# Dilated attention: score tiles of a head pair with matmuls that alternate between the halves of the rows

## The edit

A score tile now holds both heads of a pair, one head in each of its two banks, and four blocks for each head, all of one kind: own block (u = 0) or previous block (u = 1). Its matmuls alternate between the heads, that is between rows 0 to 63 and 64 to 127, and between the two banks. There are two such slots (banks 0 to 3) instead of three, and four accumulator banks (4 to 7), two for a window. The stride-16 value matmuls of a window are issued for both heads in a row, and a semaphore of their own tells that they have read PT16. The reciprocals and the scaling of a window's two heads follow one another. The matmuls stay the same in size and number, and the exponentials and masks cover the same columns, in 172 tiles instead of 176 (all of dilation 4 in the first window is one tile).

```diff
--- before.py
+++ after.py
@@ -46,50 +46,30 @@
 
 
     out = []
-
-    def add(**kw):
-        kw["q"] = len(out)
-        kw["width"] = 128 * sum(r[2] for r in kw["runs"])
-        out.append(kw)
-
     for n16 in range(2):
-        for hh in range(2):
-            def keys(n, r):
-                return slice(2048 * n + r, 2048 * (n + 1), 16)
-
-            if n16 == 0:
-                for j in range(2):
-                    add(d=16, hh=hh, n16=0, j=j, runs=[("L", 0, 8)],
-                        blk=[(keys(0, 8 * j + i), keys(0, 8 * j + i), i) for i in range(8)])
-            else:
-                for j in range(4):
-                    add(d=16, hh=hh, n16=1, j=j, runs=[("L", 0, 4), ("U", 4, 4)],
-                        blk=[(keys(1, 4 * j + i), keys(1, 4 * j + i), i) for i in range(4)]
-                        + [(keys(0, 4 * j + i), keys(1, 4 * j + i), 4 + i) for i in range(4)])
+        def tok(n, r):
+            return slice(2048 * n + r, 2048 * (n + 1), 16)
+
+        for u in range(n16 + 1):
+            for j in range(4):
+                out.append(dict(d=16, u=u, j=j, n16=n16,
+                                blk=[(tok(n16 - u, 4 * j + i), tok(n16, 4 * j + i), None, None) for i in range(4)]))
         for w in range(4 * n16, 4 * n16 + 4):
-            for hh in range(2):
+            for u in range(2):
                 blk = []
                 for b in range(4):
                     n = 4 * w + b
-                    sl = slice(128 * n, 128 * (n + 1))
-                    blk.append((sl, sl, b, n, slice(128 * b, 128 * (b + 1))))
-                up = [b for b in range(4) if 4 * w + b]
-                for i, b in enumerate(up):
-                    n = 4 * w + b
-                    blk.append((slice(128 * (n - 1), 128 * n), slice(128 * n, 128 * (n + 1)), 4 + i, n - 1,
-                                slice(128 * b, 128 * (b + 1))))
-                add(d=1, hh=hh, w=w, runs=[("L", 0, 4), ("U", 4, len(up))], blk=blk)
+                    if n >= u:
+                        blk.append((slice(128 * (n - u), 128 * (n - u + 1)), slice(128 * n, 128 * (n + 1)), n - u,
+                                    slice(128 * b, 128 * (b + 1))))
+                out.append(dict(d=1, u=u, w=w, n16=n16, blk=blk))
+            for u in range(2 if w else 1):
                 blk = []
                 for r in range(4):
-                    sl = slice(512 * w + r, 512 * (w + 1), 4)
-                    blk.append((sl, sl, r, 4 * w + r, slice(r, 512, 4)))
-                runs = [("L", 0, 4)]
-                if w:
-                    runs.append(("U", 4, 4))
-                    for r in range(4):
-                        blk.append((slice(512 * (w - 1) + r, 512 * w, 4), slice(512 * w + r, 512 * (w + 1), 4), 4 + r,
-                                    4 * (w - 1) + r, slice(r, 512, 4)))
-                add(d=4, hh=hh, w=w, runs=runs, blk=blk)
+                    blk.append((slice(512 * (w - u) + r, 512 * (w - u + 1), 4), slice(512 * w + r, 512 * (w + 1), 4),
+                                4 * (w - u) + r, slice(r, 512, 4)))
+                out.append(dict(d=4, u=u, w=w, n16=n16, blk=blk))
+            out[-1]["last"] = True
     return out
 
 
@@ -175,7 +155,7 @@
     VB = [{d: sb("VB%d_%d" % (d, i), [128, 97, 64], BF16, 114 * KB + 37248 * i + 12416 * k)
            for k, d in enumerate((1, 4, 16))} for i in range(2)]
     PT16 = sb("PT16", [128, 2, 32, 128], BF16, 187 * KB)
-    PT = [sb("PT%d" % i, [128, 8, 128], BF16, 203 * KB + 2 * KB * i) for i in range(NPT)]
+    PT = [sb("PT%d" % i, [128, 2, 4, 128], BF16, 203 * KB + 2 * KB * i) for i in range(NPT)]
     rc = [sb("rc%d" % i, [128, 512], F32, 213 * KB + 2 * KB * i) for i in range(2)]
 
     t0 = 82 * KB
@@ -220,7 +200,7 @@
     s_ones = sem("vb_ones")
     s_vb = [[sem("vb_in%d_%d" % (i, j)) for j in range(4)] for i in range(2)]
     s_sc, s_exp, s_mk, s_pv = (sem(n) for n in ("scored", "exped", "masked", "pv_done"))
-    s_acc, s_rc, s_norm = (sem(n) for n in ("acc_done", "recip_done", "attn_done"))
+    s_acc, s_rc, s_norm, s_d16 = (sem(n) for n in ("acc_done", "recip_done", "attn_done", "d16_used"))
 
     s_lnp = sem("lnp_in")
     s_cw, s_cb, s_halo0 = (sem(n) for n in ("cw_in", "cb_in", "halo_zero"))
@@ -254,19 +234,20 @@
 
         g = G[q % NG]
         if g["d"] == 16:
-            if g["n16"] == 0:
-                return PT16[:, g["hh"], 8 * g["j"]:8 * g["j"] + 8, :]
-            return PT16[:, g["hh"], :, :].rearrange("p (u b) c -> p u b c", u=2)[:, :, 4 * g["j"]:4 * g["j"] + 4, :]
-        return PT[PTN[q] % NPT][:, 0:g["width"] // 128, :]
-
-
-    PTN, ACC = {}, {}
+            b = 16 * g["u"] + 4 * g["j"]
+            return PT16[:, :, b:b + 4, :]
+        return PT[PTN[q] % NPT][:, :, 0:len(g["blk"]), :]
+
+
+    PTN, PVN, WIN = {}, {}, {}
     for q in range(4 * NG):
         g = G[q % NG]
         if g["d"] != 16:
             PTN[q] = len(PTN)
-            if g["d"] == 4:
-                ACC[q] = len(ACC)
+            if "last" in g:
+                WIN[q] = len(WIN)
+            else:
+                PVN[q] = len(PVN)
     PTQ = {n: q for q, n in PTN.items()}
 
 
@@ -383,13 +364,15 @@
 
         def qk(q):
             g = G[q % NG]
-            hp, po = q // NG, 64 * g["hh"]
-            if q >= 3:
-                pe.wait_ge(s_exp, q - 2)
-            for b in g["blk"]:
-                pos = b[2]
-                ins = pe.matmul(ps[:, 2 * (q % 3) + pos // 4, 128 * (pos % 4):128 * (pos % 4 + 1)],
-                                lhsT=KT[po:po + 64, hp, b[0]], rhs=CC[po:po + 64, hp, b[1]], start=True, stop=True)
+            hp = q // NG
+            if q >= 2:
+                pe.wait_ge(s_exp, q - 1)
+            for i, b in enumerate(g["blk"]):
+
+                for hh in range(2):
+                    po = 64 * hh
+                    ins = pe.matmul(ps[:, 2 * (q % 2) + hh, 128 * i:128 * (i + 1)], lhsT=KT[po:po + 64, hp, b[0]],
+                                    rhs=CC[po:po + 64, hp, b[1]], start=True, stop=True)
             ins.then_inc(s_sc, 1)
 
         def values(hp, d, blk, hh):
@@ -404,33 +387,37 @@
 
         def pv(q):
             g = G[q % NG]
-            hp, hh = q // NG, g["hh"]
+            hp = q // NG
             if g["d"] == 16:
                 return
-            w = g["w"]
-            n16 = w // 4
-            acc = ACC[q if g["d"] == 4 else q + 1]
-            bank = 6 + acc % 2
-            if g["d"] == 1:
-                if hh == 0:
-                    vb_wait(hp, w)
-                    if w == 0:
-                        pe.wait_ge(s_ones, 6)
-                if acc >= 2:
-                    pe.wait_ge(s_norm, acc - 1)
+            w, n16 = g["w"], g["n16"]
+            win = 8 * hp + w
+            bank = 4 + 2 * (win % 2)
+            if g["d"] == 1 and g["u"] == 0:
+                vb_wait(hp, w)
+                if w == 0:
+                    pe.wait_ge(s_ones, 6)
+                if win >= 2:
+                    pe.wait_ge(s_norm, 2 * (win - 1))
                 pe.wait_ge(s_mk, q)
-                for r in range(16):
-                    for u in range(n16 + 1):
-                        pe.matmul(ps[:, bank, r:512:16], lhsT=values(hp, 16, 16 * (n16 - u) + r, hh),
-                                  rhs=PT16[:, hh, 16 * u + r, 32 * (w % 4):32 * (w % 4 + 1)], start=(r == 0 and u == 0),
-                                  stop=False, skip_group_check=True)
+                for hh in range(2):
+                    for r in range(16):
+                        for u in range(n16 + 1):
+                            ins = pe.matmul(ps[:, bank + hh, r:512:16], lhsT=values(hp, 16, 16 * (n16 - u) + r, hh),
+                                            rhs=PT16[:, hh, 16 * u + r, 32 * (w % 4):32 * (w % 4 + 1)],
+                                            start=(r == 0 and u == 0), stop=False, skip_group_check=True)
+                ins.then_inc(s_d16, 1)
             pe.wait_ge(s_mk, q + 1)
             pt = PT[PTN[q] % NPT]
-            for i, (ksl, qsl, pos, vb, cols) in enumerate(g["blk"]):
-                fin = g["d"] == 4 and i == len(g["blk"]) - 1
-                ins = pe.matmul(ps[:, bank, cols], lhsT=values(hp, g["d"], vb, hh), rhs=pt[:, pos, :], start=False,
-                                stop=fin, skip_group_check=True)
-            ins.then_inc(s_acc if g["d"] == 4 else s_pv, 1)
+            for hh in range(2):
+                for i, (ksl, qsl, vb, cols) in enumerate(g["blk"]):
+                    fin = "last" in g and i == len(g["blk"]) - 1
+                    ins = pe.matmul(ps[:, bank + hh, cols], lhsT=values(hp, g["d"], vb, hh), rhs=pt[:, hh, i, :], start=False,
+                                    stop=fin, skip_group_check=True)
+                    if fin:
+                        ins.then_inc(s_acc, 1)
+            if "last" not in g:
+                ins.then_inc(s_pv, 1)
 
         LA = 2
         for q in range(LA):
@@ -629,34 +616,34 @@
             act.wait_ge(s_sc, q + 1)
```

(71 more changed lines are left out.)

## The computation

```python
def _dilated_branch(q, k, v, window, dilation):
    b, s, h, dh = q.shape
    d = dilation
    w = window // d                      # 128 for all three branches
    ...
    qb = sub(q).reshape(b, nb, w, d, h, dh)
    kb = band(sub(k))                    # previous block and own block
    vb = band(sub(v))
    scores = jnp.einsum('bnqrhd,bnkrhd->bnrhqk', qb, kb) * (1.0 / math.sqrt(dh))
    ...
    mask = (dist >= 0) & (dist <= w) & (kj >= 0)
    scores = jnp.where(mask[None, :, None, None], scores, NEG_INF)
    m = jnp.max(scores, axis=-1, keepdims=True)
    e = jnp.exp(scores - m)
    den = jnp.sum(e, axis=-1, keepdims=True)
    out = jnp.einsum('bnrhqk,bnkrhd->bnqrhd', e / den, vb)
    lse = jnp.transpose((m + jnp.log(den))[..., 0], (0, 1, 4, 2, 3))
    ...

def _dilated_attention(q, k, v):
    for window, dilation in ((128, 1), (512, 4), (2048, 16)):
        ...
    wts = jax.nn.softmax(jnp.stack(lses, axis=0), axis=0)
    return jnp.einsum('cbsh,cbshd->bshd', wts, jnp.stack(outs, axis=0))

def reference(x, ...):                   # x (8, 4096, 1024)
    h = x @ w_in[i]                      # q, k, v of 8 heads of 64; u, z of 8 gates
    attn = _dilated_attention(rope(q), rope(k), v)
    gm = _chunked_gmlp(gelu(u), gelu(z), ...)
    x = _layernorm(ALPHA * x + concat(attn, gm) @ w_o[i])
    a = _causal_dwconv(x @ w_ff_a[i], ...)                   # 2816 wide
    x = _layernorm(ALPHA * x + (gelu(a) * (x @ w_ff_b[i])) @ w_ff_down[i])
    x = _layernorm(ALPHA * x + sigmoid(x @ w_ple_gate[i] + b) * (p[i] @ w_ple_in[i]))
```

## Baseline

| | |
|---|---|
| time, median of 3 runs | 2230.24 us (2223.67 to 2451.41) |
| profiled execution | 2225.88 us |
| its span, slowest core (8 cores 2188.5 to 2224.3) | 2224.3 us |
| TensorE busy / weight loads | 1973.1 us (89%) / 1021.4 us (46%) |
| VectorE busy | 1264.0 us (57%) |
| ScalarE busy | 791.6 us (36%) |
| GpSimd busy | 234.9 us (11%) |
| mean granted TensorE clock, slowest core | 0.926 |
| chain that ended last, score matmuls (line 391) | 8% of the span |

### Its profile

The page is one execution under the profiler, slowest core; times in us unless marked ns, Lnnn a source line. Parts: engine busy times, 40 slices in busy tenths (PEclk is TensorE's granted clock), DMA queues, the critical chain, the costliest instruction groups (busy, mean ns, idle before and its releaser), DMA issues.

```text
span 2224.3 us, 35959 instructions; the slowest of 8 cores (2188.5 to 2224.3 us)
## 1 busy us (share of the span) xinstructions
PE 1973.1 (89%) x11504; PEld 1021.4 (46%) x11504; DVE 1264.0 (57%) x1695; ACT 791.6 (36%) x1447; POOL 234.9 (11%) x386
## 2 busy tenths in 40 slices
PE   3699999999999859989999998998998998998974
PEld 1244444677777624444444444444444444444332
DVE  1635444344444335658738838838838838838736
ACT  1122232666676505314314314314314314314401
POOL 2112122311000010010000000001001001001011
PEclk9899999786887769999999999999999999999987
DMA  9546644785400164444453553652553652653520
GB/s 148 91 66 94 95 79 70 123 139 90 83 2 1 26 218 133 115 151 144 136 180 104 179 178 95 185 184 87 190 183 84 198 179 81 204 166 100 156 67 38
DMA packets 178723, 269.27 MB, mean 121 GB/s; under 512 B 64944, under 2 KB 81584, under 8 KB 176944
## 3 DMA queue, kind: packets, MB, share of 16 engines
q1 hardware_dynamic: 162624, 228.49, 34.6%
q0 software_dynamic: 15920, 38.48, 13.1%
HBM read 284.01 MB, written 43.38 MB: 147 GB/s over the span
## 4 chain that ended last, share of the span: by engine, by line
PE 65%; DVE 15%; issue 9%; DMA 3%; ACT 3%; another core or an unknown queue 2%; SPq 1%; POOL 1%; DVEq 1%; POOLq 0%; ACTq 0%
PE ps L503 13%; PE ps L492 12%; PE ps L391 8%; PE ps L318 7%; PE ps L468 5%; PE ps L431 5%; PE ps L314 4%; DVE x L861 4%; PE ps L450 3%; PE ps L424 3%; DVE lnst L850 3%; DVE cacc L934 2%; PE ps L457 1%; ACT cacc L697 1%
## 5 line engine op out<-in xcount | busy, mean ns | idle before, releaser
L492 PE MATMUL ps<-CC,ring 128*128 128x512 bf16 x2816 | 648.5, 386 | 49.2 <-DVE gT L966 47.2
L492 PEld LDWEIGHTS ps<-CC,ring 128*128 128x128 bf16 x2816 | 276.7, 99 | 388.3 <-issue 82.8
L503 PE MATMUL ps<-ring,gT 128*128 128x512 bf16 x1408 | 305.4, 379 | 1.2 <-DVE gT L966 1.2
L704 ACT ACTIVATE cacc<-cacc 128x512 f32<-128x512 f32 x176 | 110.9, 630 | 432.4 <-DVE cacc L937 432.4
L694 ACT COPY abuf<-ps 128x512 f32<-128x512 f32 x176 | 102.7, 584 | 401.9 <-PE ps L492 401.9
L503 PEld LDWEIGHTS ps<-ring,gT 128*128 128x128 bf16 x1408 | 137.6, 98 | 167.6 <-issue 2.3
L641 ACT ACTIVATE PT<-ps 128x1024 bf16<-128x1024 f32 (+2 forms) x176 | 172.4, 997 | 104.8 <-PE ps L391 104.1
L391 PE MATMUL ps<-CC,KT 64*128 64x128 bf16 x1368 | 198.9, 315 | 9.1 <-ACT PT L641 6.1
L934 DVE SCALAR_TENSOR_TENSOR cacc<-abuf,cw,cacc 128x512 f32<-128x512 f32 x176 | 131.8, 749 | 122.7 <-ACT cacc L697 122.5
L1044 POOL TENSOR_SCALAR mvr<-mvr 128x1 f32<-128x1 f32 x96 | 43.0, 448 | 1302.9 <-DVE mvr L854 1302.9
L878 DVE SCALAR_TENSOR_TENSOR x<-x,ps 128x1024 f32<-128x1024 f32 x32 | 37.8, 1217 | 237.4 <-PE ps L503 237.4
(11 more groups left out here) (92 smaller groups left out, 1974.5 us busy)
## 6 DMA issues: line engine op xcount, KB each, us to landing
ring<-tape SPq DMA_DIRECT2D x528, 256.0 KB, 2.8
wog<-tape SPq DMA_DIRECT2D x112, 256.0 KB, 5.3
tape<-wch POOLq DMA_DIRECT2D x84, 256.0 KB, 13.3
x<-x SPq DMA_DIRECT2D x32, 512.0 KB, 5.4
out<-x SPq DMA_DIRECT2D x32, 512.0 KB, 4.0
XT<-xT POOLq DMA_DIRECT2D x8, 1024.0 KB, 21.5
VB<-vscr SPq DMA_DIRECT2D x16, 512.0 KB, 5.9
vscr<-vst SPq DMA_DIRECT2D x32, 128.0 KB, 4.8
```

The costliest lines, as they stand in the source:

```text
L492: ins = pe.matmul(ps[:, 2 * half + f % 2, :], lhsT=ring[m % NR][:, 128 * kc:128 * (kc + 1)], rhs=CC[:, kc, 512 * w:512 * (w + 1)], start=( ...
L503: ins = pe.matmul(ps[:, 2 * tt + hf, :], lhsT=gT[:, f, 128 * tt:128 * (tt + 1)], rhs=ring[m % NR][:, 512 * hf:512 * (hf + 1)], start=(f == ...
```

## Expected

The prediction took TensorE to bound the kernel nearly everywhere, with ScalarE next in attention. Some 15 us from stride-16 tiles and the rest from windows made 62 us: 2230 - 62 = 2168 us, range 2135 to 2212 us.

## On the chip

Change in run time: -1.3%.

The changed kernel takes 2203.04 us (median of 4 runs, 2195.95 to 2206.41) against 2230.24 us before (median of 3). The ratio is 0.9865, with a 95% interval of 0.9835 to 0.9895: about 28 us faster (27 us by the two medians, 30 us by the ratio), where 62 us were forecast. The profiled execution took 2195.95 us, and its slowest core has a span of 2194.3 us. Some executions of every kernel have a lower granted clock on one die or on both and take longer; they are left out of all medians and ratios, so that two of the experiments are told by a single execution.

A forecast was written before the change was run, and what follows sets the result against it.

The forecast's parts named there:

- 47 of the 62 us on the windows: Attention windows: save the rest beyond the stride-16 tiles' 15 us; early windows a few tenths each, later ones more.
- the strided matmuls wait for their operands: Score matmuls at strides 4 and 16: they wait for operands rather than the array, so two halves should be fed side by side.
- TensorE's work in the stage at 265 us: Attention stage: TensorE's work falls from 353 to about 265 us.
- The score matmuls were put at 105 us: Attention stage: score matmuls in different 64-row halves run two at once, so 195 us of TensorE become about 105.
- the next limit: Attention stage: ScalarE's 245 us become the next limit, so TensorE's saving doesn't all reach the end.
- 15 us from the 48 stride-16 score tiles: Stride-16 score tiles: 1.45 us each now, ScalarE would hold them at about 1.1 us, saving some 15 us over 48.
- The stage was put at 305 us: Whole attention stage, 367 us before: about 305 us after the change, 62 us saved.
- added waits from two slots instead of three: Score slots in attention: losing the third adds hand-off waits; the slower case had 0.2 us exposed on 172 tiles.
- a lower clock of a TensorE that idles more: Attention stage: the idle TensorE will see a low clock somewhat more often; no separate size given.

## Review

### Why the prediction had the direction and missed the size

The change made the kernel about 28 us faster (2230.24 to 2203.04 us, ratio 0.9865, interval 0.9835 to 0.9895). The prediction said 62 us, with a time of 2168 us and a range of 2135 to 2212 us. The time lies inside that range, but the saving is less than half of the forecast. Its mechanism was right; two terms of its sum were not. It gave the traffic under the stage no cost, and that took back about 20 us. It also put 47 of the 62 us on the windows, which gave 3 us, or 19 us with that traffic left out.

**The main cause of the gain.** Score matmuls that contract over 64 rows and lie in different halves of the array run at the same time. At the full clock a score tile of eight went from 0.62 to 0.40 us with adjacent tokens, from 1.11 to 0.64 us at stride 4 and from 2.10 to 1.15 us at stride 16. With both heads taken from the same half, and all else as changed, the old durations and the old time came back: 1.0005 of the kernel before. So the overlap is the whole gain, within 0.3%. The Trainium skill, "TensorE: Matmul & The Clock Gate", Part 3, "The mechanism", states that weight loads overlap matmuls in flight only where the row group differs. The traces agree in what one half does (0.62, 1.11 and 2.10 us, no overlap) and what two do, and show that the matmuls themselves overlap too.

**Right: what bounds the stage and what the overlap gives.** The prediction said that the strided matmuls wait for their operands, so that two halves could be fed side by side, and it put TensorE's work in the stage at 265 us, down from 353. The trace has 272 us on the slowest core, and 265 us on a core with the conversions left out. The score matmuls were put at 105 us and take 119. ScalarE, at 245 us busy, was named as the next limit; TensorE now waits for its exponentials for 32 us of the stage, against 7 us before (means of 8 cores). At the full clock a window of two heads takes 7.07 us, against 7.18 us (first half of the sequence) and 8.1 us (second half) before.

**Wrong: a term was missing.** The sum held TensorE, ScalarE and their hand-offs, and took the transfers under the stage as free. GpSimd issues 42 weight conversions of 256 KB there, 28 of them in the first head pair, beside the loads of the values. Before, TensorE's longer work hid most of this: the share of the DMA engines was 0.92 from 400 to 490 us, and only two cores waited for the values. With faster attention the values of the second half of the sequence come too late on five of eight cores, by 19 to 32 us. Instructions seem to come late as well: every longer wait that the profile puts down to "issue" (it shows nothing that TensorE waits for) ends within 1.6 us of the landing of a packet of instructions. TensorE's waits of both kinds rose from 9.0 to 23.5 us (means of 8 cores). Head pair 1 therefore didn't gain at all (104.0 to 106.8 us), while pairs 2 to 4 gained 36 us. With the conversions left out of both kernels the distance between them grew from 28 to 50 us, and that between their stages from 33.5 to 52.6 us. So the traffic cost the changed kernel about 20 us more than the kernel before.

**Wrong: where the saving lies.** The prediction took 15 us from the 48 stride-16 score tiles and left 47 us to the windows. Timed by their exponentials, the tiles gave 32 us and the windows 3 us; with the conversions left out, 34 us and 19 us. The 15 us rest on a misread row. The run of 64 matmuls in 11.63 us was taken for eight stride-16 tiles of 1.45 us each, but two of the eight stand alone ahead of it, and its last 16 matmuls are tiles of strides 1 and 4:

```profile
715.95 2.11 PE L391 MATMUL ps<-CC,KT 64*128 64x128 bf16 x8
...
719.01 2.11 PE L391 MATMUL ps<-CC,KT 64*128 64x128 bf16 x8
...
722.88 11.63 PE L391 MATMUL ps<-CC,KT 64*128 64x128 bf16 x64
```

Within the run the stride-16 matmuls of one head start 0.24 us apart, 1.9 us for a tile. The windows were given what was left of the 62 us, about 1.5 us for each (both heads). At the full clock a window gained 0.1 us in the first half of the sequence and 1 us in the second. The two errors have opposite signs. The stage was put at 305 us, and with the conversions left out it takes 307.4 us; that the two are so near is in part luck.

**Wrong, without a measured price: slots and clock.** The prediction counted on added waits from two slots instead of three and on a lower clock of a TensorE that idles more. The kernel before with two slots took 1.0009 of its time (0.9989 to 1.0029), so there the slot costs nothing; for the changed kernel the cost is not shown. The granted clock of the stage did not fall but rose, from 0.80 to 0.83 in the mean of the cores and from 0.78 to 0.82 on the slowest, where TensorE's busy share fell from 96% to 79%. What part of the gain comes with it is not shown.

**What the change's words claim.** The alternation of the matmuls is not what makes them overlap. With four blocks of one head and then four of the other the tiles take 0.41, 0.65 and 1.16 us, and an execution took 2207.5 us. What matters is that the other head's matmuls stand at most four places away, with no full-height matmul between. In the kernel before, where 16 matmuls of one head run straight into those of the other, four pairs overlap and no more.

**Left open.** Moving the first batch of conversions by half a pair made the wait for the values disappear and the issue waits grow from 8.3 to 18.6 us, and the time stayed at 2202.1 us. That the issue waits are waits for instructions is read from the times of the packets, and no run changes these packets alone; that the traffic causes the waits is shown, for they are zero on all eight cores without the conversions. Whether a third slot would help the changed kernel was not tried. What the traffic costs each kernel by itself is known only roughly, 8.5 to 25 us before and 27.6 to 45 us after, by stages or by times.

### What to carry to other kernels

When a compute stage gets faster, look at what runs under it: add up the transfers that must land in the new, shorter time, above all in its first part, and read the DMA share there. Half-height matmuls of two heads gain by standing within four places of each other in the queue, in any order, as long as they lie in different halves and no full-height matmul stands between. Count the matmuls of a merged row of the timeline before taking its price: a run can hold tiles of several kinds. Moving competing traffic is not removing it; leave it out once to see its whole price before choosing a place for it.

### What the runs showed of the hardware

- Eight matmuls of 64x128 by 128 in one half take 0.62, 1.11 and 2.10 us when the tokens are 2, 8 and 32 bytes apart, at the full clock. The step from 0.62 to 1.11 us at 8 bytes was not expected. The Trainium skill, "SBUF — State Buffer", section "Door 1: The DMA port swizzle", puts the free stride of bf16 at 8 elements; here 4 elements nearly double the time of the scores, so the measurement differs. The weights are strided as well as the moving operand, and the runs don't separate the two.
- With both halves the same eight take 0.40, 0.64 and 1.15 us: the limit by stride holds for each half by itself, and two halves are read side by side.
- The strided matmuls don't feel the clock. In the kernel before, the tile of stride 4 takes 1.11 us at 697.93 us, in a stretch at 1.2 GHz, and 1.11 us at 703.16 us, at 2.4 GHz; tiles of stride 16 take 2.1 us at either. Tiles of adjacent tokens take 0.62 us at the full clock and 1.03 us at the low one. In the changed kernel it is 0.64 us at both for stride 4, and 0.40 and 0.61 us for adjacent tokens.

```profile
697.93 1.11 PE L391 MATMUL ps<-CC,KT 64*128 64x128 bf16 x8
684.00:702.00 18.00, 16.93 (x158) 13.44 (x157) 7.76 (x14) 11.23 (x16) 0.00 (x0) 0.50 0.01 3
703.50:718.00 14.50, 14.50 (x168) 11.07 (x165) 7.93 (x12) 11.72 (x15) 0.00 (x0) 1.00 0.00 1
```

- The overlap reaches over four matmuls: four of one half queued ahead of four of the other cost no more than alternating ones (0.41 against 0.40 us), and with 16 of one half queued ahead, four pairs overlap (40 places in the eight traces of the kernel before).
- Under conversions that fill the DMA engines TensorE's matmuls show "issue" waits: 1 to 14 us for a core in the changed kernel, 11 to 25 us with the conversions moved (up to 6.8 us each), and none without them. Each of over 0.5 us ends 0.6 to 1.6 us after a 16 KB packet of the instruction queue has landed.
